# A gated mixer with a product-key expert layer: state outputs later in the step, forget gates first, an angle table built by two engines, and fetched rows and branch weights spread differently over the second half

### What does this kernel compute?

```python
def reference(x, ...):
    h = concat(meta tokens (16), x (512), zeros to a multiple of 128)
    hn = rmsnorm(h, mix_norm_g)
    proj = hn @ w_in                        # q, k, v (8 heads x 64), f (8), u (512), gate (2 x 1024)
    log_f = log_sigmoid(f + b_forget)
    # attention: logit[t,s] = q.k / 8 + cumsum(log_f)[t] - cumsum(log_f)[s], causal softmax, times v
    att = forgetting_attention(q, k, v, log_f)
    # 32 groups x 16 channels, one complex diagonal state of 64 per group
    abar = exp((a_re + i a_im) dt);  bbar = (abar - 1) / a * b
    xs[t] = abar * xs[t-1] + bbar u[t];  y = Re(c xs) + d_skip * u
    z = gelu(y)
    g = sigmoid(gate + b_gate)
    merged = g[0] * (att @ w_att_branch) + g[1] * ((z @ w_glu_val) * sigmoid(z @ w_glu_gate))
    h = h + merged @ w_out
    hn = rmsnorm(h, ffn_norm_g)
    # per token and each of 8 heads: scores of 2 x 128 keys, top 16 of each, top 16 of the 256 sums
    idx, best = product_key_top16(hn @ w_query, sub_keys)          # 128 experts of 16384 per token
    w = softmax(best) * gelu(expert_u[idx] . hn)
    h = h + sum_k w[k] * expert_v[idx[k]]
    return rmsnorm(h, out_norm_g)[16:528]
```

### Which lines change?

- In each loop step, TensorE forms the state output `y` after the transposed probabilities and the product with V instead of before them, and ScalarE empties it in that order.
- The forget gates' projection stands ahead of the k and q projections, and ScalarE takes its exponential and logarithm between the k tiles.
- The angle table is built by `double_table`: GpSimd makes state tiles 0 to 7, VectorE tiles 8 to 15, between the shifted forget gates and their cumulated sum.
- The second loop works one fetched row in each step instead of two; each merge step of the second half takes two instead of one, and 32 rows instead of 24 stand around the output projection. The sum before the search stays 70.
- The second half's `att` and `val` weights use the three slots of the second ring, the `gg` weights the four slots of the third ring, loaded once the last `y` is formed; the output weights are loaded two merge steps behind.

```diff
--- before.py
+++ after.py
@@ -97,9 +97,10 @@
 ROWS = 4 * PICKS
 
 
-ROWS_BEFORE_LOOP, ROWS_PER_STEP, ROWS_PER_MERGE, ROWS_BEFORE_QUERY = 6, 2, 1, 24
+ROWS_BEFORE_LOOP, ROWS_PER_STEP, ROWS_PER_MERGE, ROWS_BEFORE_QUERY = 6, 1, 2, 32
 EARLY = ROWS_BEFORE_LOOP + NT * ROWS_PER_STEP + DC * ROWS_PER_MERGE + ROWS_BEFORE_QUERY
 LATE = ROWS - EARLY
+FIRST_DVE_CHUNK = 8
 AHEAD = 9
 
 
@@ -123,7 +124,8 @@
 
     order = [(("hn", i), None) for i in range(3)] + [(("u", 0, c), None) for c in range(SC)]
     order += [(("hn", i), None) for i in range(3, TT + 1)] + [(("B", a), None) for a in range(2)]
-    order += [((kind, 0, c), None) for kind in "kq" for c in range(AC)] + [(("f", 0), None), (("vm", 0), None), (("v", 0), None)]
+    order += [(("f", 0), None)] + [((kind, 0, c), None) for kind in "kq" for c in range(AC)]
+    order += [(("vm", 0), None), (("v", 0), None)]
     for hf in range(2):
         if hf:
             order += [((kind, 1, c), None) for kind in "kq" for c in range(AC)] + [(("v", 1), None)]
@@ -134,8 +136,8 @@
             if i < NT:
                 order += [(("S",) + heads[hf][i], "turn")]
             if i >= 1:
-                order += [(("y", hf, i - 1), (3, 1)), (("PT",) + heads[hf][i - 1], "turn"),
-                          (("O",) + heads[hf][i - 1], "turn"), (("gate", hf, i - 1), (3, 0))]
+                order += [(("PT",) + heads[hf][i - 1], "turn"), (("O",) + heads[hf][i - 1], "turn"),
+                          (("y", hf, i - 1), (3, 1)), (("gate", hf, i - 1), (3, 0))]
             if i + 1 < NT:
                 order += [(("bu_re", hf, i + 1), (2, 0)), (("bu_im", hf, i + 1), (2, 1))]
         for c in range(DC):
@@ -369,9 +372,9 @@
             p, k = place[name]
             return psum_filled[p], k + 1
 
-        def branches(hf):
-            return [((kind, hf, c), w[c], product((kind, hf, c)))
-                    for c in range(DC) for kind, w in (("att", w_att), ("gg", w_gg), ("val", w_val))]
+        def branches(hf, kinds):
+            weights = {"att": w_att, "gg": w_gg, "val": w_val}
+            return [((kind, hf, c), weights[kind][c], product((kind, hf, c))) for c in range(DC) for kind in kinds]
 
         def projections(kind, w, hf):
             return [((kind, hf, c), w[c], product((kind, hf, c))) for c in range(w.shape[0])]
@@ -383,15 +386,15 @@
         loads1 = projections("u", w_u, 0) + projections("k", w_k, 0) + projections("q", w_q, 0) + values(0)
         loads1 += projections("gate", w_g, 0)
         branch_from1 = len(loads1)
-        loads1 += branches(0)
+        loads1 += branches(0, ("att", "gg", "val"))
         wo_from = len(loads1)
         loads1 += [(("wo", c), w_out[:, c, :], (wo_read, c + 1) if c < DC - 1 else product(("wout", 1))) for c in range(DC)]
         loads1 += projections("u", w_u, 1)
         loads2 = projections("qry", w_query, 0) + projections("k", w_k, 1) + projections("q", w_q, 1) + values(1)
         loads2 += projections("gate", w_g, 1)
         branch_from2 = len(loads2)
-        loads2 += branches(1)
-        loads3 = projections("qry", w_query, 1) + [(("ahead", n), expert_u[n], product(("ahead", n))) for n in range(AHEAD)]
+        loads2 += branches(1, ("att", "val"))
+        loads3 = branches(1, ("gg",)) + projections("qry", w_query, 1) + [(("ahead", n), expert_u[n], product(("ahead", n))) for n in range(AHEAD)]
         slots1 = [ring[:, s, :] for s in range(NW1)]
         slots2 = [region(O_QT[0], SLOT), region(O_UT[0], SLOT), temp[:, T_LOOP:T_LOOP + SLOT]]
         slots3 = [region(O_VX, SLOT), region(O_VX + SLOT, SLOT), region(O_KT, SLOT), region(O_KT + SLOT, SLOT)]
@@ -406,6 +409,41 @@
             if n >= len(slots):
                 sp.wait_ge(*loads[n - len(slots)][2])
             sp.dma_start(slots[s][:, 0:src.shape[1]], src).then_inc(landed[s], 16)
+
+        def double_table(eng, chain, first, end, scratch):
+
+            one = lambda k: small[:, k, first:end]
+            ec, es, t1, t2 = one(10), one(11), one(32), one(33)
+            turn = [(28, 29), (30, 31)]
+            n, lvl = 1, 0
+            while n < W0:
+                m = min(n, W0 - n)
+                re, im = turn[lvl % 2] if lvl else (10, 11)
+                re2, im2 = turn[(lvl + 1) % 2]
+                per = max(1, min(end - first, SLOT // m))
+                for a in range(first, end, per):
+                    b = min(a + per, end)
+                    tmp = scratch[:, 0:(b - a) * m].rearrange("p (a b) -> p a b", a=b - a)
+                    bc = small[:, re, a:b].unsqueeze(2).to_broadcast([P, b - a, m])
+                    bs = small[:, im, a:b].unsqueeze(2).to_broadcast([P, b - a, m])
+                    src_c, src_s = ecos[:, a:b, 0:m], esin[:, a:b, 0:m]
+                    dst_c, dst_s = ecos[:, a:b, n:n + m], esin[:, a:b, n:n + m]
+                    chain(eng.tensor_tensor(dst_c, src_c, bc, ALU.mult))
+                    chain(eng.tensor_tensor(tmp, src_s, bs, ALU.mult))
+                    chain(eng.tensor_tensor(dst_c, dst_c, tmp, ALU.subtract))
+                    chain(eng.tensor_tensor(dst_s, src_s, bc, ALU.mult))
+                    chain(eng.tensor_tensor(tmp, src_c, bs, ALU.mult))
+                    chain(eng.tensor_tensor(dst_s, dst_s, tmp, ALU.add))
+                if 2 * n < W0:
+                    chain(eng.tensor_tensor(t1, one(re), one(re), ALU.mult))
+                    chain(eng.tensor_tensor(t2, one(im), one(im), ALU.mult))
+                    chain(eng.tensor_tensor(one(re2), t1, t2, ALU.subtract))
+                    chain(eng.tensor_tensor(t1, one(re), one(im), ALU.mult))
+                    chain(eng.tensor_tensor(one(im2), t1, t1, ALU.add))
+                n *= 2
+                lvl += 1
+            assert n // 2 == W0 - META
+            return small[:, re, :], small[:, im, :]
 
         block = ctx.enter_context(nc.Block())
         expert_v_rows = expert_v.rearrange("a p n -> (a p) n")
@@ -461,18 +499,26 @@
                     sp.wait_ge(xgain_stored, 16)
                     sp.wait_ge(h1_stored, 32)
                     sp.dma_start(fin, h1_dram[0]).then_inc(res_landed[0], 16)
-                if branch_from2 + 6 <= n < branch_from2 + 6 + 2 * DC and (n - branch_from2) % 2 == 0:
-                    c = (n - branch_from2 - 6) // 2
+                if n == branch_from2 + 2:
+                    filled(sp, ("y", 1, NT - 1))
+                    for c in range(4):
+                        load_weight(sp, 2, c)
                     sp.wait_ge(state_ready, 2 * NT)
-                    sp.dma_start(wout[:, c, :], w_out[:, c, :]).then_inc(wout_landed, 16)
-                if n == branch_from2 + 21:
+                if n >= branch_from2 + 4 and (n - branch_from2) % 2 == 0:
+                    c = (n - branch_from2) // 2
+                    if c + 2 < DC:
+                        load_weight(sp, 2, c + 2)
+                    sp.dma_start(wout[:, c - 2, :], w_out[:, c - 2, :]).then_inc(wout_landed, 16)
+                if n == branch_from2 + 13:
                     residual_in(2)
                     residual_in(3)
-            for m in range(4):
+            for c in (DC - 2, DC - 1):
+                sp.dma_start(wout[:, c, :], w_out[:, c, :]).then_inc(wout_landed, 16)
+            for m in range(DC, DC + 4):
                 load_weight(sp, 2, m)
             residual_out(2)
             residual_out(3)
-            for n in range(4, len(loads3)):
+            for n in range(DC + 4, len(loads3)):
                 load_weight(sp, 2, n)
 
             def load_u(n):
@@ -543,41 +589,13 @@
             pool.memset(cd[:], 0.0).then_inc(consts_ready, 1)
 
             pool.memset(ecos[:, :, 0:1], 1.0)
-            chain(pool.memset(esin[:, :, 0:1], 0.0))
+            pool.memset(esin[:, :, 0:1], 0.0).then_inc(table_begun, 1)
+            pool.wait_ge(table_begun, 1)
             pool.wait_ge(sincos_ready, 1)
...
+            cn, sn = double_table(pool, chain, 0, FIRST_DVE_CHUNK, ptmp)
+            pool.memset(small[:, 32, 0:FIRST_DVE_CHUNK], 0.0).then_inc(table_ready, 1)
+
+            pool.wait_ge(table_rest_ready, 1)
             cm, sm = ecos[:, :, META], esin[:, :, META]
             pool.tensor_tensor(carry[:, 4, :], cn, cm, ALU.mult)
             chain(pool.tensor_tensor(carry[:, 5, :], sn, sm, ALU.mult))
@@ -794,11 +812,11 @@
                         logits(*heads[hf][i])
                     if i >= 1:
                         gate_part(hf, i - 1, 0)
+                        turn_prob(*heads[hf][i - 1])
+                        gate_part(hf, i - 1, 1)
+                        times_v(*heads[hf][i - 1])
+                        gate_part(hf, i - 1, 2)
                         c_times_x(hf, i - 1)
-                        gate_part(hf, i - 1, 1)
-                        turn_prob(*heads[hf][i - 1])
-                        gate_part(hf, i - 1, 2)
-                        times_v(*heads[hf][i - 1])
                         gate_part(hf, i - 1, 3)
                     if i + 1 < NT:
```

(33 more changed lines are left out.)

### What did one profiled run look like?

How to read it: one execution, slowest core, us unless ns; L and a number is a source line. 1 busy time by engine, 2 the same in 40 slices (tenths; PEclk the granted TensorE clock), 3 DMA queues, 4 the chain that set the end, 5 groups by cost and what they waited for, 6 DMA issues and landing times.

```text
span 1776.7 us, 20535 instructions
## 1 busy us (share of the span) xinstructions
PE 1628.6 (92%) x6606; PEld 1162.4 (65%) x6606; DVE 1198.8 (67%) x2646; ACT 326.1 (18%) x751; POOL 916.9 (52%) x1129
## 2 busy tenths in 40 slices
PE   7979999997888888988789999999999999999996
PEld 6557785884677747877446666665666666666663
DVE  4366522686998358889876666666666666666676
ACT  3133231121332211258400000001000000000001
POOL 6955500486888146830364544554554544554442
PEclk9989999998999998999999999999999999999998
DMA  6312164446554787410499999999999999999997
GB/s 228 107 48 72 42 195 144 153 139 225 170 168 153 264 292 272 131 36 0 176 398 409 409 409 409 408 408 409 369 409 408 409 409 409 409 402 409 409 409 293
DMA packets 139100, 489.48 MB, mean 275 GB/s; under 512 B 16496, under 2 KB 17008, under 8 KB 138880
## 3 DMA queue, kind: packets, MB, share of 16 engines
q0 software_dynamic: 73728, 268.47, 39.2%
q1 hardware_dynamic: 65280, 219.85, 34.1%
HBM read 483.53 MB, written 4.72 MB: 275 GB/s over the span
## 4 chain that ended last, share of the span: by engine, by line
DMA 42%; POOL 20%; PE 16%; DVE 11%; issue 8%; ACT 2%; DVEq 0%; POOLq 0%; SPq 0%; ACTq 0%
DMA ring<-in_expert_v,chosen 25%; DMA ring<-in_expert_rows,chosen 16%; PE pair L689 10%; POOL ring L655 5%; DVE ring L1359 3%; DVE ring L1356 2%; PE pair L963 2%; POOL temp L603 2%; POOL gate_all L604 2%; PE pair L879 2%; POOL gate_all L600 2%; DVE temp L1569 1%; DMA gate_all<-in_w_gg 1%; POOL gate_all L605 1%; POOL gate_all L599 1%
## 5 line engine op out<-in xcount | busy, mean ns | idle before, releaser
L950 PE MATMUL pair<-temp,hnT 128*128 128x512 f32 x984 | 446.1, 596 | 22.1 <-DVE hnT L1235 17.7
L655 POOL DMA_INDIRECT ring<-in_expert_rows,chosen x256 | 278.4, 1087 | 358.3 <-DVE ring L1356 315.0
L1359 DVE SCALAR_TENSOR_TENSOR ring<-ring,chosen 128x1024 f32<-128x1024 f32 x256 | 328.9, 1285 | 156.4 <-DMA ring<-in_expert_v,chosen 154.7
L941 PE MATMUL pair<-hnT,temp 128*128 128x256 f32 x1904 | 430.4, 379 | 0.0
L941 PEld LDWEIGHTS pair<-hnT,temp 128*128 128x128 f32 x1904 | 361.8, 190 | 100.0 <-issue 56.4
L1356 DVE SCALAR_TENSOR_TENSOR ring<-ring 128x1024 f32<-128x1024 f32 x256 | 326.9, 1290 | 142.6 <-DMA ring<-in_expert_rows,chosen 142.2
L655 POOL DMA_INDIRECT ring<-in_expert_v,chosen x256 | 265.9, 1039 | 254.9 <-DVE ring L1359 231.6
L950 PEld LDWEIGHTS pair<-temp,hnT 128*128 128x128 f32 x984 | 185.2, 190 | 216.1 <-issue 204.4
L1209 ACT ACTIVATE hnT<-pair 128x256 f32<-128x256 f32 x119 | 45.5, 384 | 800.1 <-PE pair L941 800.1
L689 PE MATMUL pair<-hnT,gate_all 128*128 128x256 f32 x656 | 148.5, 383 | 1.4 <-issue 1.4
L689 PEld LDWEIGHTS pair<-hnT,gate_all 128*128 128x128 f32 x656 | 124.1, 192 | 17.9 <-issue 1.7
(11 more groups left out here) (287 smaller groups left out, 2030.1 us busy)
## 6 DMA issues: line engine op xcount, KB each, us to landing
temp<-in_expert_v SPq DMA_DIRECT2D x128, 512.0 KB, 6.8
temp<-in_expert_u SPq DMA_DIRECT2D x119, 512.0 KB, 6.8
gate_all<-in_w_query SPq DMA_DIRECT2D x27, 512.0 KB, 3.5
ring<-in_w_g SPq DMA_DIRECT2D x16, 512.0 KB, 3.5
gate_all<-in_w_g SPq DMA_DIRECT2D x11, 512.0 KB, 3.8
gate_all<-in_expert_u SPq DMA_DIRECT2D x9, 512.0 KB, 3.5
ring<-in_w_u SPq DMA_DIRECT2D x8, 512.0 KB, 4.0
ring<-in_w_out SPq DMA_DIRECT2D x8, 512.0 KB, 4.7
```

What stands on the lines that cost most here:

```text
L655: pool.indirect_dma_start(out=gathered[:, g % SLOTS, :], out_offset=None, in_=(expert_rows, expert_v_rows)[part], in_offset=bass.IndirectO ...
L941: mm = pe.matmul(u_out[n % 2], u_in[:, n % 2, c * P:(c + 1) * P], hnT[:, c, FIRST[1]:L], start=(c == 0), stop=(c == DC - 1))
L950: mm = pe.matmul(pairs[i][:, b * 512:(b + 1) * 512], weighed[n][:, i * P:(i + 1) * P], v_in[:, n % 2, b * 512:(b + 1) * 512], start=False, ...
L1359: dve.scalar_tensor_tensor(out=fin, in0=slot, scalar=wsel[:, at:at + 1], in1=fin, op0=ALU.mult, op1=ALU.add).then_inc(row_done, 1)
```

### How fast was the old version?

| | |
|---|---|
| median of 3 runs | 1781.14 us (1779.34 to 1784.6) |
| the profiled execution, own time | 1778.59 us |
| its span in the trace | 1776.7 us |
| mean granted TensorE clock | 0.981 |
| PE busy | 1628.6 us (92%) |
| DVE busy | 1198.8 us (67%) |
| POOL busy | 916.9 us (52%) |
| ACT busy | 326.1 us (18%) |
| DMA, mean over the span | 275 GB/s |

### Did it help?

The edit saved 0.97% of the run time.

The changed kernel takes 1766.45 us (median of 6 runs, 1763.48 to 1768.03) against 1782.87 us (median of 6 runs, 1779.34 to 1790.92) for the kernel before on the same chip: ratio 0.9903, 95% interval 0.9881 to 0.9926; the quotient of the two medians is 0.9908. It is faster, by 16.4 us, which is under 1%. The span of the profiled execution fell from 1776.7 to 1761.8 us, by 14.9 us.

The account below looks back on a forecast made before the run. TensorE was to limit both loops, with the stretch from 865 us left DMA-bound at 398 GB/s. Set-up 5, first loop 11, second loop 22, merge 5, less search 5, sum to 38 us: 1743 us, range 1727 to 1763 us.

Parts of the forecast that it names:

- the search: Second search: eight more rows ahead cost 10 us of VectorE, 5.2 us slack before the one-hot stage swallows half: 5 us back.
- the set-up: Before the first loop: half a table each ends VectorE's 5.6 us wait for GpSimd's table, its share fitting idle time: 5 us.
- the merge: Second half's merge: seven weight slots end the starving, but eight more rows make 20 MB, about 50 us instead of 55: 5 us.
- The first loop: First loop: with `y` later, GpSimd's state has about 3 us more and TensorE becomes the limit: 11 us gained.
- The second loop: Second loop: halved rows take about 32 us from GpSimd and 21 us from VectorE; then TensorE limits: 22 us gained.
- The sweep: From 865 us to the end: DMA engines fully busy at 398 GB/s, 442 rows remain, so its 912 us stay.
- The way to be slower that was named: Merge and before search: moved rows crowd weights and VectorE by 25 us, loops give under 15 us; about 1790 us; slower 0.05.
- The other half of that way: Both loops: TensorE merely moves its wait from `y` to the probabilities, delivered behind the recurrence; loops give under 15 us.

### Why was the prediction wrong?

The forecast was 38 us faster, 1743 us, and 1766.45 us was measured, 16.4 us faster than the 1782.87 us of before. The direction was right; two terms of the sum failed, the search and the set-up, and a third, the merge, was mis-sized.

**The main cause of the measured outcome.** The gain is the state output's later place: made alone in the kernel before, it gave a ratio of 0.9897 (0.988 to 0.9914), against 0.9903 (0.9881 to 0.9926) for the whole change. It shortened the first loop from 130.3 to 117.3 us and the second from 163.4 to 155.8 us, as TensorE's wait for GpSimd's states fell from 12.8 to 0.5 us and from 23.9 to 0.9 us. All other parts together moved nothing that the times show, because what the moved rows gave in the second loop (155.8 to 142.7 us, 13.1 us) they took back ahead of the second search (17.0 to 36.2 us, 19.2 us): the changed kernel with only the rows put back where they were gave 0.9899 (0.988 to 0.9918). The weight slots' 5 to 7 us in the merge and the set-up's loss of 2.9 us leave 2 to 4 us together, which is less than these intervals can show.

**The search: 5 us lost were forecast, 17.4 us were measured.** The prediction took eight more rows as 10 us of VectorE's time and let 5.2 us of VectorE's waiting before the one-hot stage swallow half. Both halves of that step failed. The rows cost 2.4 us each there (19.3 us for eight: with 24 instead of 32 rows around the output projection the stretch fell from 36.2 to 16.9 us), because VectorE waits for fetches that take 9.7 us to land beside the query weights, with six buffer slots in turn. And the wait was no slack: from VectorE's first key list to the one-hot stage the search lasted 89.8 us when that list started 16.9 us after the last residual sum, and still 87.8 us when it started 36.2 us after it, so only 2 us of the delay were swallowed. Scores can be emptied only as lists are finished: in the changed kernel ScalarE waited 52.3 us for VectorE's lists there (12.6 us before), and TensorE behind it. VectorE's wait before the one-hot stage lies behind products that TensorE begins after the last query, and it was still there, 6.2 us, when everything came 17 us late. TensorE's timeline around its last waits before (start us, duration us; idle before and releaser in brackets):

```profile
743.21 0.68 PE L830 MATMUL pair<-gate_all,temp 128*128 128x128 f32 x4 [0.63 <-ACT temp L1001]
743.73 31.25 PE L689 MATMUL pair<-hnT,gate_all 128*128 128x256 f32 x144
```

And in the changed kernel:

```profile
679.16 1.19 PE L848 MATMUL pair<-gate_all,temp 128*128 128x128 f32 x4 [6.75 <-ACT temp L1019]
680.14 6.05 PE L707 MATMUL pair<-hnT,gate_all 128*128 128x256 f32 x16
...
724.18 1.19 PE L848 MATMUL pair<-gate_all,temp 128*128 128x128 f32 x4 [5.05 <-ACT temp L1019]
725.16 33.36 PE L707 MATMUL pair<-hnT,gate_all 128*128 128x256 f32 x144
```

From its first query product to the end of the 144 products TensorE took 97.1 us before (677.9 to 775.0) and 114.4 us in the changed kernel (644.1 to 758.5). Of the 17.4 us more, 12.0 us are waits for ScalarE (12.8 us against 0.8 us). The rest is slower products, mostly right behind these waits: behind the wait of 6.75 us 16 products took 6.05 us instead of 3.62 us, at a granted clock of 0.57 from 679 to 686 us, near the lower of its two levels (1.2 GHz). The prediction had neither.

**The set-up: a gain of 5 us was forecast, a loss of 2.9 us was measured.** The failed step is that VectorE's half of the angle table would fit into its idle time. That half ran from 42.3 to 90.9 us, 48.6 us, longer than the 32.8 us that VectorE had waited for the forget gates before, and the cumulated gates came only behind it. VectorE's timeline in the changed kernel, then one line of GpSimd's:

```profile
43.59 0.17 DVE L438 TENSOR_TENSOR gate_all<-gate_all 128x8 f32<-128x8 f32 x1
43.79 0.97 DVE L439 TENSOR_TENSOR gate_all<-gate_all 128x8 f32<-128x8 f32 x1
...
52.26 0.19 DVE L433 TENSOR_TENSOR gate_all<-gate_all,temp 128x32 f32<-128x32 f32 x1
52.49 1.88 DVE L434 TENSOR_TENSOR gate_all<-gate_all 128x32 f32<-128x32 f32 x1
...
90.92 0.68 DVE L1353 SCALAR_TENSOR_TENSOR gate_all<-gate_all 8x528 f32<-8x528 f32 x1
```

```profile
52.42 1.90 POOL L431 TENSOR_TENSOR gate_all<-gate_all 128x1024 f32<-128x1024 f32 x1
```

Up to 65 us, while GpSimd worked on its own half, twelve of these instructions took 0.9 to 2.4 us where their equals took 0.17 to 0.25 us, and each of the twelve ended within 0.1 us behind a GpSimd instruction (54.37 us against 54.32 us for the pair at 52.4 us above). This is what the Trainium skill, GPSIMD Engine Reference, section Key points, states: the two engines share their interfaces to SBUF, the on-chip memory, with contention when VectorE's instructions have two SBUF inputs; the trace agrees, with 1.88 us against 0.19 us for the same 128x32 shape. The twelve were 15.5 us longer in sum than their equals. Without that, as an estimate, the half takes 33 us and ends at 75 us, and the cumulated gates, 6.3 us of work behind it, are there before TensorE's last product ahead of the loop ends at 89.7 us. So it is this stretching, which the prediction put at nothing, that made the half too long. GpSimd had its own half ready at 69.9 us and waited 21.1 us for VectorE's. TensorE then waited 7.7 us for the cumulated gates instead of 3.2 us:

```profile
97.40 2.15 PE L753 MATMUL pair<-gate_all,temp 128*128 128x272 f32 x4 [7.68 <-DVE gate_all L1362]
```

With the old set-up in the changed kernel the first row maximum started at 97.6 us instead of 100.4 us.

**The merge: a gain of 5 us was forecast, 3.1 us were measured** with the output projection. Up to the first product of the output projection it went from 54.7 to 52.2 us. The mechanism was half right: the weight slots alone are worth 5.1 to 6.8 us (84.2 us in the kernel before, or 85.9 us in it with the state output late, to 79.1 us in the changed kernel with the rows where they were), but they did not end the starving. TensorE's waits for branch weights fell from 10.0 to 7.3 us, and 2.4 us for output weights came in. Nor did the stretch go by its bytes at 398 GB/s: it ran at 336 GB/s, and taking the eight rows out again made it only 2.0 us shorter, no more than two traces differ by.

**The first loop: a gain of 11 us was forecast, 13.0 us were measured**, and TensorE is its limit, busy 111.5 of 117.3 us, as forecast.

**The second loop: a gain of 22 us was forecast, 20.7 us were measured**, near in size: 7.6 us of it are the state output's place and 13.1 us the halved rows. GpSimd's busy time fell by 33 us where 32 us had been put; VectorE's fell by 27 us instead of 21 us, as a row took 1.75 us there (428.2 us of the kernel before) and not the mean of 1.29 us. The prediction laid the longer state instructions to the fetches; in the trace they stand beside VectorE's rows (1.59 us at 428.95 us, beside that row; 0.73 us in the first loop). With two rows a step and the late state output, VectorE was the fuller engine, busy 142.7 of 155.8 us, with GpSimd at 135 us; with one row TensorE leads with 131 of 142.7 us.

**The sweep was left alone by the forecast** with its 442 remaining rows, and it stayed: 999.5 and 1001.0 us with the one-hot stage.

The way to be slower that was named, rows crowding VectorE before the search, is what ate the gain. The other half of that way, TensorE's wait moving from the state output to the probabilities, did not happen in the first loop (12.8 us became 2.2 us). In the second it largely did as long as two rows stood in a step (23.9 us became 19.2 us), and one row a step left 8.7 us of it.

### What carries over to other kernels?

Price moved work at the place where it lands: the same fetched row cost 0.8 us in the second loop (13.1 us for 16), 2.4 us ahead of the search (19.3 us for 8), and by single traces about 0.25 us in the merge (2.0 us for 8) and 0.7 us in the sweep (5.8 us for 8), where traces with the same rows differ by up to 2.5 us and 4 us. A wait at the end of a stage is slack only if the chain that ends it does not itself start with the engine that waits; look for what paces the stage from its first instruction. When half of a job goes to an idle engine, count what that engine must do behind it, and that both halves may slow each other.

### What did the runs show of the hardware?

VectorE's instructions with two inputs from SBUF, the on-chip memory, were stretched to about six and ten times their length beside GpSimd's table work: 0.17 us became 0.97 us at 128x8, and 0.19 us became 1.88 us at 128x32. Instructions with one input were stretched too. The cast of the cumulated gates took 1.95 us beside GpSimd's table in the kernel before, and 0.42 us behind it in the changed one (80.06 and 94.09 us of the spans). It goes both ways: in the second loop of the kernel before a row took VectorE 1.75 us instead of 1.22 us, and the state instruction of GpSimd beside it 1.59 us instead of 0.73 us. GpSimd's own issue of a fetch took 0.94 us where no row of VectorE was running as it began, and up to 1.99 us where one was:

```profile
647.36 1.99 POOL L673 DMA_INDIRECT ring<-in_expert_rows,chosen  x1 [0.30 <-issue]
...
657.86 0.94 POOL L673 DMA_INDIRECT ring<-in_expert_rows,chosen  x1 [0.30 <-issue]
```

A fetch of 128 rows of 4 KB landed 4.4 us after its issue in the second loop (131 GB/s in all) and 9.7 us ahead of the search (349 GB/s).
